# Stage 1 of a hybrid attention and state-space layer: units for x, B and C placed ahead of z's, V copied and then scaled

## The diff under test

X units run in slots 4 to 18 (from slot 5 on the first of each slot ahead of Q, K and V), C units in slots 6 to 19, z units in slots 7 to 17, up to two a slot. The weights of x, B and C are loaded ahead of z's. ScalarE copies V unscaled from PSUM to SBUF after the squares and scales it there at the end of the slot; the transposes of the next latents wait for the copy. The x tiles 2 and 3 go to the buffer `raw`, whose padding is set later, and are issued when the weights wA have landed. VectorE takes over the rope tables from GpSimd (slot 1) and the diagonal matrices from ScalarE (two in slot 2, three in slot 5), scales wA in slot 0, wX in slots 3 and 4 and wz in slot 6, and copies the next latents from PSUM between the scaling of Q and that of K. ScalarE takes the squares of the first latents ahead of the square of the third x tile.

```diff
--- before.py
+++ after.py
@@ -168,6 +168,8 @@
             wX = sba("wX", [128, 8, 1024], BF16)
             diag = sba("diag", [128, 5, 8, 128], BF16)
             raw = sba("raw", [128, 8, 518], BF16)
+            xin0 = xin + [raw[:].rearrange("p a b -> p (a b)")[:, 2048 * i:2048 * i + 2048].bitcast(F32) for i in range(2)]
+            xin_ = lambda t: xin0[t] if t < 4 else xin[t % 2]
...
@@ -225,29 +227,34 @@
...
-            def zi(s):
-                return s - 1 if 0 <= s - 1 < NT else None
-
-            NX = {5: 1, 6: 2, 7: 2, 8: 3, 9: 3, 10: 2, 11: 2, 12: 2, 13: 2, 14: 2, 15: 2, 16: 3, 17: 3, 18: 3}
+            NX = {4: 1, 5: 3, 6: 2, 7: 2, 8: 2, 9: 2, 10: 2, 11: 2, 12: 2, 13: 2, 14: 2, 15: 2, 16: 3, 17: 3, 18: 2}
+            NZ = {7: 2, 8: 2, 9: 2, 10: 2, 11: 2, 12: 1, 13: 1, 14: 1, 15: 1, 16: 1, 17: 1}
+            NC = {6: 3, 7: 3, 8: 2, 9: 2, 10: 2, 11: 2, 12: 2, 13: 2, 14: 2, 15: 2, 16: 2, 17: 3, 18: 3, 19: 2}
...
+            def zl(s):
+                return in_slot(NZ, s)
...
             def xh(s):
-                return xl(s)[:1] if s > 5 else []
+                return xl(s)[:1] if s > 4 else []
 
             def xt(s):
                 return xl(s)[len(xh(s)):]
 
             def cl(s):
-                return xl(s - 1)
+                return in_slot(NC, s)
...
@@ -282,23 +289,17 @@
                 pool_const()
...
-                G.memset(raw[:, :, 0:4], 0.0)
-                G.memset(raw[:, :, 516:518], 0.0).then_inc(g_pad, 1)
...
-                G.wait_ge(a_rope, 1)
-                G.wait_ge(d_par, PAR)
-                for half in range(2):
-                    for tab_, col_ in ((tq, B_GQR), (tkk, B_GKR)):
-                        g_ = pbc[:, col_ + 16 * half:col_ + 16 * half + 16]
-                        G.tensor_tensor(tab_[:, 2 * half:2 * half + 2].rearrange("p k c n -> p (k c) n"), sincos.rearrange("p k c n -> p (k c) n"),
-                                        bc(g_, 2 * NT, 1, [128, 2 * NT, 16]), ALU.mult).then_inc(g_tq, 1)
 
             def sp1():
-                for t in range(2):
-                    Y.dma_start(out=xin[t][:], in_=x_d[tk(t), :]).then_inc(d_xin[t], 16)
+                for t in range(4):
+                    if t >= 2:
+                        Y.wait_ge(d_xin[t % 2], 16)
+                        Y.wait_ge(d_wA, 144)
+                    Y.dma_start(out=xin_(t)[:], in_=x_d[tk(t), :]).then_inc(d_xin[t % 2], 16)
...
                 for s in range(-1, LAST + 2):
-                    t = s + 3
-                    if 2 <= t < NT:
-                        Y.wait_ge(v_xn, t - 1)
-                        Y.wait_ge(a_xs, t - 1)
-                        Y.dma_start(out=xin[t % 2][:], in_=x_d[tk(t), :]).then_inc(d_xin[t % 2], 16)
+                    t = s + 5 if s < 1 else s + 3 if s >= 3 else NT
+                    if 4 <= t < NT:
+                        Y.wait_ge(d_xin[t % 2], 16 * (t // 2))
+                        Y.wait_ge(v_xn, t - 3 if t < 6 else t - 1)
+                        Y.wait_ge(a_xs, t - 3 if t < 6 else t - 1)
+                        Y.dma_start(out=xin_(t)[:], in_=x_d[tk(t), :]).then_inc(d_xin[t % 2], 16)
...
-                        T.wait_ge(a_diag, 5)
+                        T.wait_ge(v_diag, 5)
...
-                            T.wait_ge(a_V, t)
+                            T.wait_ge(a_Vc, t)
...
+                def latent_squares(s):
+                            A.wait_ge(p_L, s + 1)
+                            A.wait_ge(v_h, s + 2)
+                            if s >= 2:
+                                A.wait_ge(v_Bk, s - 1)
+                                A.wait_ge(p_cT, s - 1)
+                            A.activation(scrl[:, 0:256], psL[:, 0:256], AF.Square, scale=256 ** -0.5, accum_out=vl[s % 2][:, 0:1])
+                            A.activation(scrl[:, 256:384], psL[:, 256:384], AF.Square, scale=128 ** -0.5, accum_out=vb[(s + 1) % 2][:, 1:2])
+                            A.activation(scrl[:, 384:416], psL[:, 384:416], AF.Square, scale=96 ** -0.5, accum_out=vl[s % 2][:, 2:3]).then_inc(a_ls, 1)
+                            A.copy(cn[s % 2][:], psL[:, 0:384]).then_inc(a_cn, 1)
...
                 for s in range(-2, LAST + 1):
                     if 0 <= s < NT:
...
+                    if s == 0:
+                        latent_squares(s)
                     t = s + 2
...
@@ -458,28 +471,17 @@
                         if t > 0:
...
                         A.activation(scrk[:], psK[:], AF.Square, scale=96 ** -0.5).then_inc(a_sk, 1)
-                        if s <= 5:
-                            A.wait_ge(g_const, CONST)
-                            for cc in range(8):
-                                col_ = C_CONVW + 8 * (s - 1) + cc
-                                ins = A.mul(diag[:, s - 1, cc, :], ident_b[:], pcol[:, col_:col_ + 1])
-                            ins.then_inc(a_diag, 1)
...
+                        A.wait_ge(p_V, t + 1)
+                        if t == 0:
+                            A.wait_ge(g_ones, 1)
+                        A.copy(Vt[:, t, :, 0:64], psV[:].rearrange("p (h d) -> p h d", d=64)).then_inc(a_Vc, 1)
+                    if 0 < s < NT:
+                        latent_squares(s)
...
                         c_act(n)
                     t = s - 1
                     if 0 <= t < NT:
-                        A.wait_ge(p_V, t + 1)
+                        A.wait_ge(a_Vc, t + 1)
                         A.wait_ge(v_r, t + 4)
-                        A.mul(Vt[:, t, :, 0:64], psV[:].rearrange("p (h d) -> p h d", d=64), rb[s % 2][:, 1:2]).then_inc(a_V, 1)
+                        A.mul(Vt[:, t, :, 0:64], Vt[:, t, :, 0:64], rb[s % 2][:, 1:2]).then_inc(a_V, 1)
...
+                def latents_out(t):
+                    V.wait_ge(p_cT, t + 1)
+                    if t > 0:
+                        V.wait_ge(p_V, t)
+                    V.tensor_copy(cT[:].rearrange("p c k -> p (c k)"), psCT).then_inc(v_cT, 1)
+
                 for s in range(-2, LAST + 1):
-                    if s == -1:
+                    if s == 0:
                         V.wait_ge(d_wA, 144)
...
-                    t = s - 1
-                    if 0 <= t < NT:
-                        V.wait_ge(p_cT, t + 1)
-                        if t > 0:
-                            V.wait_ge(p_V, t)
-                        V.tensor_copy(cT[:].rearrange("p c k -> p (c k)"), psCT).then_inc(v_cT, 1)
                     for n in xh(s):
...
                         V.scalar_tensor_tensor(Bk[:], vl[t % 2][:, 2:3], EPS, Ak[t % 2][:], ALU.add, ALU.mult).then_inc(v_Bk, 1)
                         if s == 1:
+                            V.wait_ge(a_rope, 1)
+                            for half in range(2):
+                                for tab_, col_ in ((tq, B_GQR), (tkk, B_GKR)):
+                                    g_ = pbc[:, col_ + 16 * half:col_ + 16 * half + 16]
+                                    V.tensor_tensor(tab_[:, 2 * half:2 * half + 2].rearrange("p k c n -> p (k c) n"), sincos.rearrange("p k c n -> p (k c) n"),
+                                                    bc(g_, 2 * NT, 1, [128, 2 * NT, 16]), ALU.mult).then_inc(v_tq, 1)
+                        if s == 6:
                             V.wait_ge(d_wz, 128)
                             for dc in range(8):
                                 V.tensor_scalar(wz[:, dc, :], wz[:, dc, :], pcol[:, C_LNMIX + dc:C_LNMIX + dc + 1], None, ALU.mult).then_inc(v_wz, 1)
-                        if s in (4, 5):
-                            V.wait_ge(d_wX[s - 4], 64)
-                            for dc in range(4 * (s - 4), 4 * (s - 4) + 4):
+                        if s in (3, 4):
+                            V.wait_ge(d_wX[s - 3], 64)
+                            for dc in range(4 * (s - 3), 4 * (s - 3) + 4):
                                 V.tensor_scalar(wX[:, dc, :], wX[:, dc, :], pcol[:, C_LNMIX + dc:C_LNMIX + dc + 1], None, ALU.mult).then_inc(v_wX, 1)
+                        for k in {2: [0, 1], 5: [2, 3, 4]}.get(s, []):
+                            V.wait_ge(g_const, CONST)
+                            V.tensor_tensor(diag[:, k], bc(ident_b[:], 8, 1, [128, 8, 128]),
+                                            bc(pcol[:, C_CONVW + 8 * k:C_CONVW + 8 * k + 8], 128, 2, [128, 8, 128]), ALU.mult).then_inc(v_diag, 1)
                         V.wait_ge(a_sq, t + 1)
...
                         v_then(V.tensor_scalar(vb[s % 2][:, 10:18], ssk[:], Bk[:], EPS, ALU.add, ALU.subtract))
+                    if s == 0:
+                        latents_out(0)
                     if s <= NT:
                         if s + 2 < NT:
...
                         V.tensor_tensor(Qtm[t % 2][:, :, 0:64], q3[:, :, 0:64], bc(rqk[:, 2:10], 64, 2, [128, 8, 64]), ALU.mult).then_inc(v_qn, 1)
+                        if s < NT:
+                            latents_out(s)
                         if t >= 2:
                             V.wait_ge(d_KT[t % 2], 16 * (t // 2))
```

(44 more changed lines are left out.)

## The computation

```python
h = rms_norm(x, ln_mix_g)
c_q, c_kv, k_pe, z, xbc, dt_raw = split(h @ w_in, [256, 128, 32, 512, 1024, 16])
q = rms_norm(c_q, q_a_norm_g) @ w_uq                  # 8 heads of 96
k_nope, v = split(rms_norm(c_kv, kv_a_norm_g) @ w_ukv, [64, 64])   # of each head
k = concat([k_nope, k_pe of every head])
q, k = rms_norm(q, q_norm_g), rms_norm(k, k_norm_g)   # of each head
# rotary positions on the last 32 columns of q and k
xbc = silu(conv over 5 tokens(xbc, conv_w) + conv_b)  # depthwise: x (512), B (256), C (256)
# later: attention; scans over x, B, C, dt; y * silu(z); projection; MLP
```

## The kernel as it stood

| | before |
|---|---|
| time, median of 3 runs | 1061.5 us (1059.92 to 1093.8) |
| profiled execution, its own time | 1056.21 us |
| its span on the slowest core | 1055.2 us |
| PE, DVE, ACT, POOL busy | 90%, 55%, 51%, 38% |
| mean granted clock of the cores | 0.964 to 0.972 |
| first TensorE work; stage 1's last TensorE group (L423) | 20 to 30 us; 233.09 us |
| PE busy in 60 to 70, 80 to 90, 150 to 160 us | 6.28, 10.00, 8.08 us |

### One profiled run, no edit

How to read it: one execution, slowest core, us unless ns; L and a number is a source line. 1 busy time by engine, 2 the same in 40 slices (tenths; PEclk the granted TensorE clock), 3 DMA queues, 4 the chain that set the end, 5 groups by cost and what they waited for, 6 DMA issues and landing times.

```text
span 1055.2 us, 21533 instructions; the slowest of 8 cores (1047.9 to 1055.2 us)
## 1 busy us (share of the span) xinstructions
PE 948.8 (90%) x6554; PEld 476.4 (45%) x6554; DVE 575.3 (55%) x1269; ACT 535.1 (51%) x844; POOL 402.3 (38%) x559
## 2 busy tenths in 40 slices
PE   1559999987888888888887999999999999999998
PEld 0224444444555555555543444444444444444443
DVE  5577777721857677676654446152434434251617
ACT  1687767647979998998954540202121121202020
POOL 8254444313935445553410131424233232414050
PEclk9789999997989998999988999999999999999999
DMA  9946455429112224423376316222222222220007
GB/s 134 193 96 135 111 122 108 97 71 182 55 47 67 54 63 77 95 60 68 77 135 177 107 33 100 41 40 41 40 40 41 41 40 41 40 41 1 1 21 299
DMA packets 106735, 85.30 MB, mean 81 GB/s; under 512 B 70560, under 2 KB 89600, under 8 KB 106624
## 3 DMA queue, kind: packets, MB, share of 16 engines
q1 hardware_dynamic: 88112, 60.36, 23.0%
q0 software_dynamic: 18512, 23.56, 14.9%
HBM read 76.79 MB, written 14.94 MB: 87 GB/s over the span
## 4 chain that ended last, share of the span: by engine, by line
PE 62%; ACT 13%; issue 9%; DVE 9%; DMA 3%; SPq 1%; POOL 1%; DVEq 1%; ACTq 0%; POOLq 0%
PE p_ps_o L1353 21%; PE p_ps_u L1226 12%; ACT s_PT L997 11%; PE p_ps_t L1226 9%; PE p_psB L345 3%; PE p_ps_l L826 3%; PE p_psB L355 2%; PE p_ps_o L1266 2%; PE p_ps_o L1268 2%; DMA s_xin<-x 2%; PE p_psB L413 1%; PE p_psQ L386 1%; DVE s_state L1055 1%; PE p_psL L403 1%; DMA s_xt<-x 1%
## 5 line engine op out<-in xcount | busy, mean ns | idle before, releaser
L1367 DVE TENSOR_TENSOR s_x<-s_x,p_ps_o 128x512 f32<-128x512 f32 x256 | 175.6, 688 | 248.7 <-PE p_ps_o L1353 248.3
L997 ACT ACTIVATE s_PT<-p_ps_l 128x1024 bf16<-128x1024 f32 x256 | 250.3, 1022 | 24.0 <-PE p_ps_l L826 21.6
L1353 PE MATMUL p_ps_o<-s_wdn,s_actT 128*128 128x512 bf16 x1024 | 222.3, 379 | 0.0
L1240 POOL TENSOR_TENSOR s_actT<-s_rl 128x512 bf16<-128x512 bf16 x128 | 132.8, 1038 | 188.3 <-ACT s_rl L1233 183.4
L826 PE MATMUL p_ps_l<-s_QT,s_KT 96*128 96x512 bf16 x512 | 160.0, 395 | 31.3 <-ACT s_PT L997 27.8
L1233 ACT ACTIVATE s_rl<-p_ps_u 128x512 bf16<-128x512 f32 x72 | 42.8, 595 | 264.9 <-PE p_ps_u L1226 263.6
L1353 PEld LDWEIGHTS p_ps_o<-s_wdn,s_actT 128*128 128x128 bf16 x1024 | 100.0, 98 | 121.0
L838 PEld LDWEIGHTS p_ps_o<-s_Vt,s_PT 128*128 128x128 bf16 x2048 | 100.8, 100 | 67.5 <-issue 12.0
L1226 PE MATMUL p_ps_u<-s_hT,s_wup 128*128 128x512 bf16 x576 | 130.7, 379 | 0.0
L838 PE MATMUL p_ps_o<-s_Vt,s_PT 128*128 128x65 bf16 x2048 | 108.6, 197 | 1.0 <-ACT s_PT L997 0.6
L1226 PE MATMUL p_ps_t<-s_hT,s_wup 128*128 128x512 bf16 x448 | 101.3, 379 | 0.0
(11 more groups left out here) (211 smaller groups left out, 1318.7 us busy)
## 6 DMA issues: line engine op xcount, KB each, us to landing
s_xin<-x SPq DMA_DIRECT2D x16, 512.0 KB, 4.8
s_accb<-accd SPq DMA_DIRECT2D x32, 256.0 KB
s_xt<-x SPq DMA_DIRECT2D x16, 512.0 KB, 3.5
s_wup<-w_up POOLq DMA_DIRECT2D x8, 1024.0 KB, 9.2
s_wdn<-w_dn POOLq DMA_DIRECT2D x8, 1024.0 KB, 8.1
out<-s_x SPq DMA_DIRECT2D x16, 512.0 KB, 2.8
xsc<-s_xst SPq DMA_DIRECT2D x24, 128.0 KB, 3.2
s_wX<-w_in POOLq DMA_DIRECT2D x8, 256.0 KB, 19.1
```

Source lines behind the costliest of these rows:

```text
L997: A.activation(PT[i % NPT][:], ps_l[i % NPL][:], AF.Exp, scale=96 ** -0.5).then_inc(a_E, 1)
L1240: G.tensor_tensor(actT[:, fc, tb_ * 512:(tb_ + 1) * 512], rl[iu % 2][:], rl[iu % 2][:], ALU.mult).then_inc(g_act, 1)
L1353: ins = T.matmul(psD[n % 4], lhsT=actT[:, fc, tk(t)], rhs=wdn[sl][:, fc, cs], start=fc == 0, stop=fc == 3)
L1367: V.tensor_tensor(x1[:, t, cs], x1[:, t, cs], psD[n % 4], ALU.add).then_inc(v_acc, 1)
```

## A guess before measuring

Stage 1 was taken as bound by a token-tile cycle of some 10.4 us until about 80 us, then by PE; -6 - 7.8 - 2 + 2.7 + 6 + 3.1 = -4.0 us gave 1057.5 us, range 1050 to 1065.

## On the chip

The edit cost 2.1% of the run time.

| | before | after |
|---|---|---|
| time, median of 5 runs each | 1061.5 us | 1085.08 us |
| ratio to before | 1 | 1.0206, 95% interval 1.0187 to 1.0226 |
| profiled execution, its own time | 1056.21 us | 1078.72 us |
| its span on the slowest core | 1055.2 us | 1077.7 us |
| DVE, ACT busy | 55%, 51% | 53%, 49% |

The ratio leaves out runs in which one die ran disturbed; the median of 1085.08 us includes them.

A forecast was written before the change was run, and what follows sets the result against it.

The forecast's parts named there:

- The load of x: Start of stage 1: issuing the third and fourth x tile once wA has landed, about 20 us, takes off 6 us.
- The earlier copy: Stage 1's early cycles: copying the next latents before K and xn scaling saves 0.68 + 0.87 us each, 7.8 us over five.
- VectorE's added work: VectorE in stage 1: four rope tables cost up to 2.7 us, five diagonal blocks about 1.2 us each, 6 us.
- V unscaled: Stage 1's later cycles: an unscaled V copy no longer waits for the root, counted as a gain of only 2 us.
- Work moved behind slot 6: PE through slot 6: fill falls from 16.7 to 13.6 us, so 3.1 us of work move behind.
- afterwards PE sets the pace: Stage 1 after about 80 us: PE bounds the time; early gains count only as they bring PE's last unit forward.
- The prediction's sentence on how it could end slower: VectorE waits for latents' transposes behind PE's fill: 1 us stalls in 12 slots, no early gain, about 1070 us.

## Review

### Why the prediction was wrong

The prediction said 1057.5 us in 1050 to 1065; measured was a ratio of 1.0206, about 22 us more than before. The main cause: the new place of the latents' copy on VectorE, between the Q and the K scaling, makes VectorE wait for PE to come to the end of its slot; the xn scaling behind it, the x load that waits for xn, and the two transposing loads hold back the stores of z and of the convolution, which stand last in SyncE's list; with two z units a slot over two store buffers and up to three convolution units over three, ScalarE then cannot write, its PSUM banks stay full, and PE stops. With SyncE's stores moved ahead of the loads, and nothing else altered, the changed kernel went from 1.0206 to 0.9953 of the kernel before. ScalarE's waits for stores between 90 and 190 us went from 22.2 us to none. Both parts of the change are needed for the loss: with the copy back at the head of the slot the kernel stood at 1.0031, with the units and weights placed as before at 1.0045. The late copy by itself, in the kernel before, gave 1.0064. The first stop, at slot 7, is there with the copy at the head too (PE waits 2.3 us, with the late copy 4.0); what the late copy does is to make each stop lead to the next.

- **The load of x, 6 us off the start.** Right in size, in part by luck. The first reduction of Q's squares started at 32.74 us in place of 38.65, 5.9 us earlier. It needs more than the x tiles: with them issued early but the units and the weights' loads in the old order, the reduction started at 37.89 us, since VectorE waited 4.39 us in slot 1 for wz and scaled it for 2.19 us. So the early x tiles gave 0.8 us by themselves, and the other 5.1 us came only with z's weights out of slot 1, for which the prediction had no term. Those weights out of slot 1 without the early tiles were not run.
- **The earlier copy takes 0.68 + 0.87 us out of each of five cycles, 7.8 us.** Wrong in size in the early slots: between slots 1 and 5 the kernel with stores first took 43.54 us with the late copy and 43.89 us with the copy at the head, 0.35 us apart. In the kernel before the move alone made slots 1 to 5 2.0 us shorter (39.80 against 41.84 us), where VectorE had no added work, though its first reduction stood 1.8 us later (40.45 against 38.65 us), so that slot 5's came only 0.2 us earlier. A reading that fits: the move puts the K and xn scaling into VectorE's idle time ahead of the reduction, 7.8 us in six slots before and 0.0 after, and the change puts the diagonals and wX's scaling into the same time, which pays once.
- **VectorE's added work, 2.7 + 6 us.** The durations were right: four tables 2.8 us, five diagonals 6.2 us. Their price was not: with the copy at the head and the stores first, slots 1 to 4 took 31.17 us from reduction to reduction against 31.01 before, so two diagonals and half of wX's scaling cost 0.2 us there, net of ScalarE's diagonals, which had left the same slots. The start's gain went in slots 5 and 6, with three diagonals in the one and wz's scaling in the other: from slot 4's reduction to slot 5's it took 12.52 us in place of 10.83, and on to slot 6's 15.09 in place of 10.45, with one wait of PE for an x bank of 7.3 us. With the units and weights placed as before, and the three diagonals still in slot 5, these two steps took 22.8 us together, against 27.6 in the changed kernel and 21.3 before. So 1.5 us came with the diagonals in place, and 4.8 more with the new places of the units and of wz's scaling; what each of the two cost by itself is not shown. At slot 7 the early gain was spent, 100.85 against 101.37 us.
- **V unscaled, 2 us.** The wait for the scaled V was removed as said, and with the waits for the latents at the same transposes the sum fell from 15.6 to 8.3 us. What that was worth in time wasn't measured.
- **Work moved behind slot 6, 3.1 us.** Not measured by itself. It stands in the loss of 20.6 us between slot 6 and the last group (162.72 against 142.15 us), together with 11.5 us more of PE's waits between 90 and 190 us (15.3 us for banks against 3.8 us of all kinds), and a lower clock.
- **The step that failed** is "afterwards PE sets the pace". From about 80 us on the sum counted PE's own work alone; it had no term for the stores, for ScalarE's wait for a store buffer, or for two z units a slot, and so put them at nothing. Measured between 90 and 190 us: ScalarE waited 22.2 us for stores where it had waited 2.8, and PE waited 15.3 us for banks that ScalarE had not emptied where it had waited 1.9. The prediction's sentence on how it could end slower did name VectorE's wait behind PE's fill, but priced it at 1 us in each of 12 slots, and let it act on xn and x banks. The wait was real, 28.9 us between 90 and 190 us, but it acted through SyncE's list, which the prediction never walked through. In the kernel with stores first VectorE still waited 13.5 us in that window, and PE waited for nothing.

Two pages of the Trainium skill bear on this. "PSUM — Partial Sum Buffer", section "Engine vs sequencer instructions", says that the queues of ScalarE, VectorE and GpSimd are strictly first in, first out. The trace agrees: VectorE's K scaling, whose roots were there when Q was scaled at 106.05 us, starts at 117.04 us, right behind the copy at 116.76 us, before which VectorE had sat idle for 10.03 us. "DMA: Bandwidth & Descriptors", section "Anatomy of one DMA — SWDGE (gpsimd) path", says that DMA engines don't wait on semaphores, and that such a wait happens on the issuing sequencer before dispatch. The section is about DMAs issued by GpSimd, and the trace shows the same of SyncE: between 90 and 190 us it stood six times, 56.6 us in all, at its wait for xn, with the stores behind it in its list.

The clock took a part too. After PE's stops the granted clock was 0.81, 0.85 and 0.84 in the three windows from 100 to 130 us, where it was 1.00 in each before. It fell while PE stood: 0.71 from 105 to 108 us, in which PE did nothing, and 0.50 from 108 to 112 us. Eight z products that take 1.73 us at the full 2.4 GHz took 3.57 us there, at 1.2 GHz:

```profile
108.20 3.57 PE L413 MATMUL p_psB<-s_wz,s_hT 128*128 128x512 bf16 x8 [3.99 <-ACT s_xst L432]
100.00:110.00 10.00, 6.01 (x26) 2.53 (x25) 4.92 (x19) 4.03 (x12) 5.17 (x15) 0.81 0.69 145
110.00:120.00 10.00, 10.00 (x50) 4.51 (x49) 3.06 (x8) 6.12 (x9) 1.67 (x7) 0.85 0.03 7
120.00:130.00 10.00, 7.77 (x31) 3.20 (x29) 4.86 (x19) 4.17 (x13) 3.30 (x7) 0.84 0.60 165
```

The third line, the window from 110 to 120 us, shows a trap: PE reads 10.00 of 10 there at a granted clock of 0.85, so a full busy share is not PE at its full pace. The missing clock in 90 to 200 us, summed over the windows that show less than 1.00, is 6.8 us (0.19 + 0.15 + 0.16 + 0.01 + 0.09 + 0.08, times 10), an upper bound on this part, since PE was idle in some of that time.

### What to carry to other kernels

When a wait is added to one engine's list, walk down every list that hangs on it, the queue that issues the loads and stores above all: a store that frees a buffer must not stand behind a load that waits for something later. Before two outputs a slot are made from one, count the buffers and ask at which point of the issuing list each comes free. Two parts of a change that cost 0.3% and 0.6% by themselves can cost 2% together, so a wait that is harmless beside each part by itself has to be checked again with both in place.

### What the runs showed that was not expected

- The kernel before already had one such turn, from xn at 144.23 us through both transposing loads to a store that landed at 153.91 us, in the window 150 to 160 us where PE was busy for 8.08 us of 10. Taking it out by issuing the stores first made no measurable difference (0.9993): PE was then busy for 9.50 us of that window, but the stage's last group started at 233.00 us, against 233.09. Where the gain went was not followed up.
- The two transposing loads hold SyncE's issuing for 1.2 to 2.2 us each between 90 and 190 us (1.63 and 1.58 us where PE had first stopped, each over four times a plain load's 0.34 us). Whatever stands behind the pair in that list is some 3 us late even when nothing else waits.
- After the stops the lower clock stretched the next units, 3.57 us for 1.73 us, so that a wait of 4 us cost PE nearly 6 (an estimate, 3.99 + 1.84).
